# The turning of the attention weights moved to the end of each step, behind the values and the weight products

**Trace summary.** One profiled execution on the slowest core, in us unless ns is written; L12 is line 12 of the kernel. 1 busy time (PEld: TensorE's weight loads), 2 busy tenths in 40 slices (PEclk: granted clock), 3 DMA queues, 4 the chain that ended last, 5 costly groups with the idle time before them and its releaser, 6 DMA issues.

```text
span 2234.0 us, 27511 instructions
## 1 busy us (share of the span) xinstructions
PE 2168.1 (97%) x10062; PEld 1721.0 (77%) x10062; DVE 1052.5 (47%) x1525; ACT 856.3 (38%) x1281; POOL 885.2 (40%) x682
## 2 busy tenths in 40 slices
PE   7999999899999989988999999999999999999999
PEld 5875588678888867655788888888888877888887
DVE  6765746666626253466531322336743665423121
ACT  6434544532222243555442332435433344423231
POOL 3421235144444444210544444443343325444443
PEclk9999999999999999989999999999999999999999
DMA  4222123123322342100332232322222212232333
GB/s 154 78 64 76 48 76 108 44 85 123 112 95 94 108 128 76 57 29 1 107 100 95 94 100 98 111 85 75 77 76 85 76 48 94 96 102 95 94 97 101
DMA packets 54968, 193.37 MB, mean 87 GB/s; under 512 B 6096, under 2 KB 6352, under 8 KB 54480
## 3 DMA queue, kind: packets, MB, share of 16 engines
q1 hardware_dynamic: 50400, 181.58, 25.1%
q10 hardware_dynamic: 4464, 10.36, 1.4%
HBM read 189.82 MB, written 2.10 MB: 86 GB/s over the span
## 4 chain that ended last, share of the span: by engine, by line
issue 54%; POOL 28%; PE 17%; POOLq 1%; ACT 0%; DVE 0%; DMA 0%; SPq 0%; DVEq 0%; ACTq 0%
POOL wl L507 28%; PE gemm_ps L538 6%; PE gemm_ps L540 6%; PE gemm_ps L539 6%; POOLq L504 0%; POOLq L512 0%; DMA con<-con_in 0%; ACT wh L1302 0%; ACT sq L1332 0%; ACT xh L1325 0%; DVE tmp L1926 0%; ACT L1309 0%; DVE xl L1862 0%; PE turn_ps L611 0%; DVE x L1952 0%
## 5 line engine op out<-in xcount | busy, mean ns | idle before, releaser
L507 POOL TENSOR_TENSOR wl<-raw,wh 128x512 fp32r<-128x512 f32 x678 | 885.0, 1328 | 1331.0 <-ACT wh L1302 1331.0
L1302 ACT ACTIVATE wh<-raw 128x1024 fp32r<-128x1024 f32 x339 | 359.2, 1060 | 753.4 <-DMA raw<-w_in 738.0
L538 PE MATMUL gemm_ps<-xh,wh 128*128 128x512 f32 x1352 | 544.6, 403 | 28.9 <-DVE xl L1862 15.3
L540 PE MATMUL gemm_ps<-xh,wl 128*128 128x512 f32 x1352 | 529.4, 392 | 0.0
L539 PE MATMUL gemm_ps<-xl,wh 128*128 128x512 f32 x1352 | 529.3, 391 | 0.0
L539 PE MATMUL gemm_ps<-arena_r,wh 128*128 128x512 f32 (+1 forms) x1088 | 416.8, 383 | 0.0
L538 PEld LDWEIGHTS gemm_ps<-xh,wh 128*128 128x128 f32 x1352 | 255.6, 189 | 98.8 <-issue 27.9
L538 PE MATMUL gemm_ps<-arena_r,wh 128*128 128x512 f32 (+1 forms) x832 | 319.8, 384 | 1.5 <-POOL wl L507 0.9
L540 PE MATMUL gemm_ps<-arena_r,wl 128*128 128x512 f32 (+1 forms) x832 | 317.2, 381 | 0.0
L539 PEld LDWEIGHTS gemm_ps<-xl,wh 128*128 128x128 f32 x1352 | 255.8, 189 | 57.2 <-issue 5.9
L540 PEld LDWEIGHTS gemm_ps<-xh,wl 128*128 128x128 f32 x1352 | 255.5, 189 | 54.2
(11 more groups left out here) (389 smaller groups left out, 2351.5 us busy)
## 6 DMA issues: line engine op xcount, KB each, us to landing
raw<-w_in SPq DMA_DIRECT2D x339, 512.0 KB, 3.4
arena<-na_in ACTq DMA_DIRECT2D x14, 256.0 KB, 2.6
x<-x_in SPq DMA_DIRECT2D x8, 256.0 KB, 6.1
out<-x ACTq DMA_DIRECT2D x8, 256.0 KB, 2.8
arena<-alibi_in ACTq DMA_DIRECT2D x6, 256.0 KB, 3.7
con<-con_in SPq DMA_DIRECT2D x1, 1432.0 KB, 11.7
arena<-moba_in ACTq DMA_DIRECT2D x1, 1024.0 KB, 4.9
arena<-mem_in ACTq DMA_DIRECT2D x1, 1024.0 KB, 4.8
```

Source lines behind the costliest of these rows:

```text
L507: m = pool.tensor_tensor(wl[:, k, half], raw[:, k, half], wh[:, k, half].bitcast(F32), ALU.subtract)
L538: pe.matmul(o, wh[:, n % RING, w], h[:, kt, 0:width], start=(kt == 0), stop=False)
L540: last = pe.matmul(o, wl[:, n % RING, w], h[:, kt, 0:width], start=False, stop=(kt == nkt - 1))
L1302: act.activation(wh[:, k % RING, :], raw[:, k % RING, :], ACT.Copy).then_inc(high_split, 1)
```

**Timings so far.**

| | us |
|---|---|
| time, median of 3 runs (lowest to highest) | 2231.77 (2230.46 to 2236.94) |
| profiled execution, its own time | 2235.8 |
| span of its trace | 2234.0 |
| TensorE busy in the span | 2168.1 (97%) |
| VectorE, ScalarE, GpSimd busy | 1052.5, 856.3, 885.2 |
| stretch 205 to 320 (with the first attention), TensorE busy | 109.28 of 115.00, granted clock 0.99 |
| stretch 850 to 960 (window attention, most of it), TensorE busy | 106.42 of 110.00, granted clock 0.97 |
| stretch 960 to 1060 (the rest of it, and the neighbourhood attention), TensorE busy | 89.70 of 100.00, granted clock 0.93 |

**Computes.**

```python
s = q @ k.T + bias                      # 128 queries x nk keys, nk = 128 to 512
p = exp(s - s.max(-1)); p = p / (p.sum(-1) + sink)
o = p @ v                               # head dim 64
x = x + concat(o) @ w_out
```

**Modification.** In each step of `pair_attention` TensorE now does the scores, the values of three items back, `between(i)`, and the turning of two items back last. The orders of the other engines are as they were.

```diff
                     if i >= 3:
                         take(probs_copied)
+                        values(i - 3, items[i - 3])
+                    between(i)
                     if 2 <= i < n + 2:
                         turned(i - 2, items[i - 2])
-                    if i >= 3:
-                        values(i - 3, items[i - 3])
-                    between(i)
                 take(scores_used)
```

**Estimate beforehand.** TensorE was taken to set the pace in the three attentions, so only its waits could change: -8.6 + 6.8 + 2.2 + 1.5 + 1.5 = +3.4 us, so 2235 us, range 2225 to 2244 us.

**After the run.** The kernel now needs 1.0% more time.

The changed kernel takes 2257.84 us (median; 2257.04 to 2258.02) against 2231.66 us of the kernel before, measured beside it: ratio 1.0105, 95% interval 1.0089 to 1.0121. It is 26.2 us slower. The forecast was 2235 us, with a range of 2225 to 2244 us.

The account below looks back on a forecast made before the run.

Parts of the forecast that it names:

- four small costs: Bare copies +6.8 us, inverse of the neighbour norms +2.2, mixers' squares +1.5, third head pair's output +1.5.
- The wait at the turning goes: TensorE's wait for VectorE's divided weights, 6.4 us in the later two attentions, 2.2 in the first: nearly all 8.6 goes.
- In the last three steps of each attention TensorE has nothing to do between turning and values and waits for the copy: Without scores, turning to copy to values is bare: about 0.75 us with the signals, nine times, 6.8 us added.
- The squares behind the copy just fit: ScalarE's exponentials (1.6 us) and square (0.62 us) fit for one block's statistic, since scores and values take some 2.7 us.
- The inverse of the neighbour norms comes 2.2 us later: Root and inverse of the neighbour norms, already waited for 2.2 us, come some 2.2 us later through ScalarE's late work.
- The mixers' squares: ScalarE's squares for the mixers in the first attention, falling into the next step, cost about 1.5 us.
- the third pair's output: ScalarE's output of the third head pair, needed two steps on, costs about 1.5 us.
- The prediction's strongest way to a slower kernel: ScalarE's late step delays VectorE's inverse, next logits and later scores; some ten steps lose 0.7 us more, giving 2242 us.

**Why the prediction was wrong.**

The prediction weighed a gain of 8.6 us against four small costs and came to +3.4 us; the change cost 26.2 us (2257.84 against 2231.66 us, ratio 1.0105, 1.0089 to 1.0121).

**The main cause** is that the turning of the weights stands behind the weight products: with it there TensorE stands idle for 44 to 48 us in the attentions, with it ahead of them for 20 to 22 us. ScalarE works through a fixed order: copy of the turned weights, exponentials, outputs of finished head pairs, squares and copies for neighbouring stages. With the copy released only at the end of TensorE's step, all of this starts late, and TensorE (and VectorE, which also waits for it) comes to things that aren't made. Four orders of TensorE's step isolate it:

| after the scores, TensorE does | time, us | TensorE idle in the attentions, us |
|---|---|---|
| turning, values, work beside (before) | 2231.7 and 2234.3 | 19.5 |
| values, turning, work beside | 2227.8 | 21.8 |
| values, work beside, turning (the change) | 2257.8 | 48.4 |
| work beside, turning, values | 2262.4 | 43.6 |

(The work beside is the weight products and small matmuls of neighbouring stages.) The kernel before has two times because the change was measured beside the first (2231.7 us) and the other two orders beside the second (2234.3 us). The other half of the change, values ahead of the turning, costs nothing by itself: alone it made the kernel slightly faster (ratio 0.9976, 0.9962 to 0.9990), which its idle time doesn't explain; in its profile TensorE's busy time in the last two attentions was 9.0 us shorter at a granted clock of 0.98 against 0.94, and what decides that clock stays open. The clock doesn't make the loss: at a granted clock of 0.989 over the whole execution, the changed kernel took 2257.0 to 2258.0 us and the kernel before 2231.5 to 2234.5 us.

That ScalarE is held is seen in its own waits: before its copies it stood 57.0 us in the last two attentions before and 90.3 us after. The Trainium skill, "PSUM — Partial Sum Buffer", section "Engine vs sequencer instructions", calls the queues of ScalarE, VectorE and GpSimd strict FIFO; by that rule one wait at the head holds all that follows, and the trace agrees: once ScalarE stood 9.93 us for a turning, and for the last 5.3 us of it the exponentials behind that copy had their inputs ready.

Step by step:

- *The wait at the turning goes, -8.6 us.* Right for the wait, which fell from 8.6 to 0.8 us, but not as a gain. With only the values moved ahead of the turning it fell to 1.9 us as well, the wait at the scores rose from 6.3 to 10.7 us, and TensorE's idle time was 21.8 us against 19.5 us: most of the wait had moved on to the scores.
- *In the last three steps of each attention TensorE has nothing to do between turning and values and waits for the copy, +6.8 us; in full steps the next scores hide the copy.* Nearly right: TensorE waited 10.4 us, some 8.2 us of it in those nine steps. The rest came in eight full steps, 0.27 us in each.
- *The squares behind the copy just fit, 0 us.* This step failed first, by a size. It gave scores and values some 2.7 us, against 2.8 us for copy, exponentials and square, without a row for the values. In one step of the window attention the values take 0.66 us, and scores and values end 1.42 us after the scores began; with the longest items of the window attention it is 1.85 us. The square came 1.42 us too late there; six such waits cost 7.6 us.
- *The inverse of the neighbour norms comes 2.2 us later.* Not seen: its wait went from 2.2 to 2.4 us, presumably because TensorE reached it late for other reasons.
- *The mixers' squares, +1.5 us; the third pair's output, +1.5 us.* They cost 0.8 us, and 1.4 us (from 0.7 to 2.1).
- *No other wait was priced.* This was the largest miss, with the squares. The prediction followed three products of ScalarE's late step and took the rest as on time. Four more waits grew: the wait for scores rose by 6.1 us, for copied values by 4.0 us (from none), for the first inputs of the mixer's output product by 3.5 us, and for the third attention's values before they are turned by 2.3 us.

These differences (-7.8, +10.4, +7.6, +0.2, +0.8, +1.4, +6.1, +4.0, +3.5, +2.3 us) add up to +28.5 us; TensorE's idle time in the attentions grew by 28.9 us (from 19.5 to 48.4). Most of the rise at the scores comes with the values moved ahead, and not with the late ScalarE: 4.4 of the 6.1 us are there with that half of the change alone.

The prediction's strongest way to a slower kernel (a late ScalarE holds up VectorE, so that logits and then scores come later, some 7 us) comes close to those 6.1 us in size, but by luck. VectorE does wait longer for ScalarE's outputs of finished pairs, which stand ahead of its next work. In the changed kernel (us in all, times, longest):

```profile
DVE xl L2030 <- ACT xh L1431: 18.6, 5, 10.4
DVE eps L2024 <- ACT y_all L1424: 14.9, 4, 6.6
```

These were 14.1 and 3.4 us before. But with the values alone moved ahead they were 14.5 and 3.8 us, and the scores waited 10.7 us all the same, against 12.4 us in the change.

Two reorderings of ScalarE that kept the turning last bear out that ScalarE's order counts, and show why the loss can't simply be mended there. With the copy moved behind all other work of its step the waits for squares and copied values vanished, but the values then waited 33.2 us for the copy instead of 10.4 us; TensorE's idle time in the attentions was 39.3 us against 48.4 us, and the kernel took 2247.8 us. With only the exponentials moved ahead of the copy, the wait for squares vanished, that for copies rose to 22.8 us, idle time was 38.4 us, and it took 2254.0 us. What was expected of both (2235 and 2242 us) had counted the waits that would go and not what the copy would newly wait for: the same slip as in the prediction. Neither gave back the whole loss, so that ScalarE's order carries all of it is read from the waits and not shown by a run.

**What to carry to other kernels.**

Moving an instruction later on the busiest engine is priced by what the engine that consumes it has queued behind: list everything behind that wait in its fixed order, with who needs each thing and when, rather than the consumer alone. A wait on the busiest engine (here 8.6 us at the turning) may be cheap insurance that keeps another engine on time, and taking it away may win nothing: with the values alone moved ahead it fell by 6.7 us and idle time didn't. Where two small steps are moved at once, time each alone: here one half was harmless or better and the other held the whole loss.

**What the runs showed of the hardware that wasn't expected.**

The durations of small matmuls don't add up. The values of one item with 256 keys, recorded as eight matmul instructions, have records of 272 to 323 ns each, over 2.1 us in sum, and the group takes 0.66 us from first start to last end; four turnings took 0.60 us. Each one starts before the record of the one ahead of it ends. The length of a group in the timeline is the figure for a sum.
